# Own mixers of a hybrid decoder step: other places for the pooling product, the turned values, the scaled keys and two tanh

### Which function is being tuned?

```python
# B: gated delta rule, chunks of 64 in the reference
q = _l2norm(heads(q)) * (B_DK ** -0.5); k = _l2norm(heads(k)); v = heads(v)   # after conv and silu
gc = jnp.cumsum(g, axis=-1)
decay = jnp.exp(jnp.where(tri, gc[..., :, None] - gc[..., None, :], NEG_MASK))
kb, vb = k * beta[..., None], v * beta[..., None]
a_mat = jnp.tril(jnp.einsum('bhnid,bhnjd->bhnij', kb, k) * decay, -1)
t_mat = a_mat + jnp.eye(c)
u = triangular_solve(t_mat, vb); w = triangular_solve(t_mat, kb * jnp.exp(gc)[..., None])
qk = jnp.einsum('bhnid,bhnjd->bhnij', q, k) * decay
# C: HGRN2
a_mat = jnp.einsum('bhnic,bhnijc,bhnjc->bhnij', q, decay, k); intra = a_mat @ v
s = s * jnp.exp(gl_n)[..., None] + jnp.einsum('bhcd,bhce->bhde', kg_n, v_n)
# D: pooling, windows 2, 4, 8, 16
pooled = (means - x).reshape(b, l, D_GROUPS, D_GROUP_W)
y = jnp.einsum('blgc,gcd->blgd', pooled, pool_w) * pool_scale * silu(gate)
```

### What does the change do?

- `pT` moves from the buffer of `Am` to that of the gates, `sg`; GpSimd no longer waits for the pooling product before it writes `Am`.
- The pooling product goes into K's banks, which held the decay sums, and not into T; ScalarE's copy of it (`yD_ready`) reads K, and the first product z waits for that copy.
- The turn of B's values goes ahead of the decay sums' products on TensorE; it no longer waits for the copy of the pooling product.
- VectorE scales keys (`kbg`, `kend`) after each of the two decay sums, ahead of `At` and `W`; it makes `vb` after the first C take.
- C's state additions (`dSC`) go behind the first product z.
- ScalarE does the tanh of C's queries and of B's values ahead of the copies of pooled rows and of G; VectorE's steps on them go ahead of the suffix difference.

```diff
--- before.py
+++ after.py
@@ -2789,7 +2789,6 @@
         from_k, from_q, to_k, to_q = (earlier(n, 4, [OWN_UNITS, CHUNK]) for n in range(12, 16))
         At, W = from_k, from_q
         Am = sb("Am", [P, PRE_LEVELS, OWN_UNITS, CHUNK])
-        pT = Am[0:D, 0:4, :, :].rearrange("d t u n -> d t (u n)")
         X = io["rstd_row"][:, :, :].rearrange("p s t -> p (s t)").rearrange("p (u n) -> p u n", n=CHUNK)
         Y, Z, Mt = (sb(n, [P, OWN_UNITS, CHUNK]) for n in ("Y", "Z", "Mt"))
         kend, kbg = (earlier(n, 2, [OWN_UNITS, D]) for n in (4, 5))
@@ -2799,6 +2798,7 @@
         egl, eglC = sb("egl", [P, PAIRS, PER_TILE]), sb("eglC", [P, 2, OWN_CHUNKS])
         SB, SC = sb("SB", [P, OWN_CHUNKS + 1, 2, D]), sb("SC", [P, OWN_CHUNKS + 1, 2, D])
         sg = sb("sg", [P, NT, 3 * BW])
+        pT = sg[0:D, :, 0:4 * P]
 
         spans = [*(Am[:, k, :, :].rearrange("p u n -> p (u n)") for k in range(PRE_LEVELS)),
                  *(kt[:, :, :].rearrange("p t n -> p (t n)")[:, k * 512:(k + 1) * 512] for k in range(2)), sb("map", [P, 512])]
@@ -3000,25 +3000,26 @@
             need(pe, "squares_ready", 2)
             gram(0, 2)
 
+            need(pe, "silu_v")
+            need(pe, "kcT_ready")
+            for t in range(NT):
+                for n in range(2):
+                    last = nc.tensor.transpose(T[:, t, (2 + n) * P:(3 + n) * P], kvc[:, 4 + n, t * P:(t + 1) * P], ident[:, :])
+            done(last, "turn_ps")
+
             need(pe, "egl_ready", 2)
             for n, source in enumerate((from_k, from_q)):
                 need(pe, "from_ready", n + 1)
                 done(mm(K[:, n, :], same, source[:, :, :].rearrange("p u n -> p (u n)"), start=True, stop=True), "R_ps")
             done(gram(1, 0), "gram_ps")
 
-            need(pe, "kcT_ready")
+            need(pe, "pT_ready", NT)
+            need(pe, "decay_in", 2)
             for t in range(NT):
                 for g in range(4):
-                    to = BW + g * D
-                    last = mm(T[:, t, to:to + D], pT[:, t, g * P:(g + 1) * P], poolw[:, g, :], start=True, stop=True)
+                    to = t % 2 * BW + g * D
+                    last = mm(K[:, t // 2, to:to + D], pT[:, t, g * P:(g + 1) * P], poolw[:, g, :], start=True, stop=True)
             done(last, "poolw_ps")
-
-            need(pe, "silu_v")
-            need(pe, "yD_ready")
-            for t in range(NT):
-                for n in range(2):
-                    last = nc.tensor.transpose(T[:, t, (2 + n) * P:(3 + n) * P], kvc[:, 4 + n, t * P:(t + 1) * P], ident[:, :])
-            done(last, "turn_ps")
 
             def c_product(n):
 
@@ -3036,22 +3037,24 @@
 
             c_product(0)
 
-            need(pe, "kbg_ready")
-            need(pe, "kend_ready")
-            need(pe, "vb_ready", NT)
-            need(pe, "kg_ready")
-            for n, pair, odd in SPREAD:
-                t, c, ps, _ = place(n)
-                d, to = slice(odd * D, (odd + 1) * D), (2 * t + pair) * D
-                cols = slice((2 * pair + odd) * D, (2 * pair + odd + 1) * D)
-                last = mm(dSC[c][d, to:to + D], kg[ps, t, cols], rows[ps, t, R_CI:R_CI + BW][:, cols], start=True, stop=True)
-            done(last, "dSC_ps")
-
-            need(pe, "decay_in", 2)
+            need(pe, "yD_ready")
             for k in range(1, PRE_LEVELS):
                 need(pe, "am_ready", k + 1)
                 need(pe, "X_ready", k)
                 done(each_chunk(lambda u: K[:, 0, u * CHUNK:(u + 1) * CHUNK], Am[:, k, :, :], X), "z_ps")
+                if k == 1:
+
+                    need(pe, "kbg_ready")
+                    need(pe, "kend_ready")
+                    need(pe, "vb_ready", NT)
+                    need(pe, "kg_ready")
+                    for n, pair, odd in SPREAD:
+                        t, c, ps, _ = place(n)
+                        d, to = slice(odd * D, (odd + 1) * D), (2 * t + pair) * D
+                        cols = slice((2 * pair + odd) * D, (2 * pair + odd + 1) * D)
+                        last = mm(dSC[c][d, to:to + D], kg[ps, t, cols], rows[ps, t, R_CI:R_CI + BW][:, cols], start=True, stop=True)
+                    done(last, "dSC_ps")
+
                 need(pe, "z_ready", k)
                 need(pe, "Y_ready", k)
                 done(each_chunk(lambda u: K[:, 1, u * CHUNK:(u + 1) * CHUNK], Y, Z), "xz_ps")
@@ -3178,13 +3181,13 @@
             done(do(lab[:, :, :], lab[:, :, :], ACT.Ln, bias=ones[:, 0:1]), "lab_steps")
 
             done(do(kvc[:, 0:4, :], cv_qk, ACT.Tanh), "tanh_qk")
+            done(do(qcT[:, :, :], fm[:, 6:8, FM_LEAD:], ACT.Tanh, scale=0.5), "qc_tanh")
+            done(do(kvc[:, 4:6, :], cv_v, ACT.Tanh), "tanh_v")
             for n, t in enumerate(POOL_ORDER):
                 need(act, "pool_ps", n + 1)
                 done(do(pT[:, t, :], T[0:D, t, :], ACT.Copy), "pT_ready")
             need(act, "G_ps")
             done(do(G[:, :, :], K[:, :, :], ACT.Copy), "G_ready")
-            done(do(qcT[:, :, :], fm[:, 6:8, FM_LEAD:], ACT.Tanh, scale=0.5), "qc_tanh")
-            done(do(kvc[:, 4:6, :], cv_v, ACT.Tanh), "tanh_v")
             nc.scalar.preload_act_table_set("natural_log_exp_and_others")
             need(act, "lk_ready")
             done(do(kt[:, :, :], kt[:, :, :], ACT.Exp), "kt_ready")
@@ -3220,7 +3223,7 @@
                 done(do(decay[:, :, :], decay[:, :, :], ACT.Exp), "decay_ready")
             need(act, "poolw_ps")
             act.wait_ge(io["stored"]["raw_rows"], 16)
-            done(do(rows[:, :, R_DX:R_DX + BW], T[:, :, BW:], ACT.Copy), "yD_ready")
+            done(do(rows[:, :, R_DX:R_DX + BW], by_tile(K), ACT.Copy), "yD_ready")
             c_decay(1)
 
             need(act, "kx_ready")
@@ -3297,12 +3300,12 @@
             done(tt(gsel[:, :, :], over(gates[:, 0, :], PER_TILE), units(chunk_of), M), "gsel_ready")
             need(dve, "tanh_qk")
             done(stt(kvc[:, 0:4, :], kvc[:, 0:4, :], 1.0, cv_qk, A, M), "silu_qk")
-            need(dve, "suffix_ps")
-            done(tt(kg, by_tile(J[:, :, :]), rows[:, :, 0:BW], SUB), "kx_ready")
             need(dve, "qc_tanh")
             done(stt(qcT[:, :, :], qcT[:, :, :], 1.0, fm[:, 6:8, FM_LEAD:], A, M), "qc_ready")
             need(dve, "tanh_v")
             done(stt(kvc[:, 4:6, :], kvc[:, 4:6, :], 1.0, cv_v, A, M), "silu_v")
+            need(dve, "suffix_ps")
+            done(tt(kg, by_tile(J[:, :, :]), rows[:, :, 0:BW], SUB), "kx_ready")
 
 
             ts(pscale[:, :], pscale[:, :], 0.5, None, M).then_inc(weights_ready, 1)
@@ -3355,10 +3358,27 @@
                     done(tt(acc[:, :, :], acc[:, :, :], tmp[:, :, :], A), "acc_ready")
 
 
-            for n, (decay, to) in enumerate(((from_k, to_k), (from_q, to_q))):
+            def decay_sums(n):
+
+                decay, to = ((from_k, to_k), (from_q, to_q))[n]
                 need(dve, "R_ps", n + 1)
                 need(dve, "to_ready", n + 1)
                 done(tt(decay[:, :, :], by_unit(K[:, n, :]), to[:, :, :], A), "decay_in")
+
+            keys = T[:, :, 0:BW].rearrange("p t (h d) -> p t h d", h=H)
+
+            def scaled_keys(n, out, name):
+
+                for t in range(NT):
+                    ins = tt(out[:, t * H:(t + 1) * H, :], keys[:, t, :, :], over(factor[:, n, t * H:(t + 1) * H], D), M)
+                done(ins, name)
+
+            decay_sums(0)
+            need(dve, "factor_ready")
+            need(dve, "turn_ps")
+            scaled_keys(1, kbg, "kbg_ready")
+            decay_sums(1)
+            scaled_keys(2, kend, "kend_ready")
 
             need(dve, "gram_ps")
             for n, (out, name) in enumerate(((At, "At_ready"), (W, "W_ready"))):
@@ -3368,17 +3388,6 @@
                     src = J[:, odd, n * PAIRS * CHUNK:(n + 1) * PAIRS * CHUNK].rearrange("p (u n) -> p u n", n=CHUNK)
                     done(tt(out[:, us, :], src, out[:, us, :], M), name)
 
-            need(dve, "factor_ready")
-            need(dve, "turn_ps")
-            keys = T[:, :, 0:BW].rearrange("p t (h d) -> p t h d", h=H)
-            for n, out, name in ((1, kbg, "kbg_ready"), (2, kend, "kend_ready")):
-                for t in range(NT):
-                    ins = tt(out[:, t * H:(t + 1) * H, :], keys[:, t, :, :], over(factor[:, n, t * H:(t + 1) * H], D), M)
-                done(ins, name)
-            for t in range(NT):
-                by = factor[:, 0, t * H:(t + 1) * H].rearrange("p (a o) -> p a o", a=2)
-                done(tt(vb[:, t, :, :, :].rearrange("p o a d -> p a o d"),
-                        T[:, t, BW:].rearrange("p (a o d) -> p a o d", a=2, o=2), over(by, D), M), "vb_ready")
             def flip(out, in_, name):
 
                 done(V.transpose(out[:, :, :].rearrange("p u n -> p (u n)"),
@@ -3395,6 +3404,10 @@
             need(dve, "Y_ready")
             flip(X, Y, "X_ready")
             c_take(0)
+            for t in range(NT):
+                by = factor[:, 0, t * H:(t + 1) * H].rearrange("p (a o) -> p a o", a=2)
```

(3 more changed lines are left out.)

### What does the profiler show before the change?

The page is one execution under the profiler, slowest core; times in us unless marked ns, Lnnn a source line. Parts: engine busy times, 40 slices in busy tenths (PEclk is TensorE's granted clock), DMA queues, the critical chain, the costliest instruction groups (busy, mean ns, idle before and its releaser), DMA issues. The chain is left out here.

```text
span 1360.9 us, 46649 instructions; the slowest of 8 cores (1326.4 to 1360.9 us)
## 1 busy us (share of the span) xinstructions
PE 1189.4 (87%) x21075; PEld 1032.8 (76%) x21075; DVE 600.5 (44%) x1343; ACT 467.0 (34%) x994; POOL 280.2 (21%) x296
## 2 busy tenths in 40 slices
PE   2699899999999999999999999799976572899976
PEld 2688888889999999999999998567664562656744
DVE  3754454454353553544535320334135533626544
ACT  3634333443324333333343221322152220604522
POOL 0241243131240322312313100010003302200111
PEclk9898999899999999999999999899966565659859
DMA  7612112112202021021120215451000003823531
GB/s 204 177 41 64 34 34 64 34 34 64 49 34 79 13 69 50 34 79 42 41 79 3 68 42 147 118 178 60 4 5 4 7 4 86 297 80 111 182 103 64
DMA packets 76578, 98.08 MB, mean 72 GB/s; under 512 B 12771, under 2 KB 64329, under 8 KB 76246
## 3 DMA queue, kind: packets, MB, share of 16 engines
q1 hardware_dynamic: 72800, 89.72, 23.1%
q0 software_dynamic: 2272, 5.02, 1.0%
q10 hardware_dynamic: 1310, 0.37, 0.1%
HBM read 80.17 MB, written 15.48 MB: 70 GB/s over the span
## 5 line engine op out<-in xcount | busy, mean ns | idle before, releaser
L1660 PE MATMUL p_pj<-p_x_high,p_w_high 128*128 128x256 f32 x672 | 202.2, 301 | 24.7 <-DVE p_w_low L2057 24.2
L1660 PE MATMUL p_pj<-p_w_high,p_x_high 128*128 128x264 f32 (+3 forms) x704 | 220.5, 313 | 1.4 <-DVE p_w_low L2057 1.4
L1660 PE MATMUL p_pj<-p_w_low,p_x_high 128*128 128x264 f32 (+3 forms) x704 | 203.7, 289 | 0.1
L1660 PE MATMUL p_pj<-p_w_high,p_x_low 128*128 128x264 f32 (+3 forms) x704 | 203.3, 289 | 0.0
L1660 PE MATMUL p_pj<-p_x_high,p_w_low 128*128 128x256 f32 x672 | 190.3, 283 | 0.0
L1660 PE MATMUL p_pj<-p_x_low,p_w_high 128*128 128x256 f32 x672 | 190.2, 283 | 0.0
L1660 PEld LDWEIGHTS p_pj<-p_x_high,p_w_high 128*128 128x128 f32 x672 | 128.1, 191 | 28.3 <-issue 24.5
L1660 PEld LDWEIGHTS p_pj<-p_w_high,p_x_high 128*128 128x128 f32 (+1 forms) x704 | 132.3, 188 | 10.6 <-DVE p_w_low L2057 0.9
L1660 PEld LDWEIGHTS p_pj<-p_w_low,p_x_high 128*128 128x128 f32 (+1 forms) x704 | 132.8, 189 | 3.3
L1660 PEld LDWEIGHTS p_pj<-p_w_high,p_x_low 128*128 128x128 f32 (+1 forms) x704 | 132.9, 189 | 3.0 <-issue 0.2
L1660 PEld LDWEIGHTS p_pj<-p_x_low,p_w_high 128*128 128x128 f32 x672 | 128.5, 191 | 0.6
(11 more groups left out here) (653 smaller groups left out, 2382.3 us busy)
## 6 DMA issues: line engine op xcount, KB each, us to landing
p_x_raw<-in_x_fm SPq DMA_DIRECT2D x32, 512.0 KB, 6.7
p_x_rows<-in_x_rows SPq DMA_DIRECT2D x16, 1024.0 KB
work<-in_w_in SPq DMA_DIRECT2D x8, 1024.0 KB, 12.3
work<-in_w_in SPq DMA_DIRECT2D x12, 512.0 KB, 8.1
att_rows<-p_rows SPq DMA_DIRECT2D x20, 256.0 KB, 2.5
wo<-in_w_out SPq DMA_DIRECT2D x6, 512.0 KB, 5.6
c_kT<-att_rows SPq DMA_DIRECT2D x10, 256.0 KB, 4.6
work<-in_x_fm SPq DMA_DIRECT2D x2, 1024.0 KB, 9.5
```

What stands on the lines that cost most here:

```text
L1660: last = mm(out, lhs[a], rhs[b], start=start and n == 0, stop=stop and n == 2)
```

### What were the times without the change?

| what | before |
|---|---|
| time, median of 3 runs (lowest to highest) | 1358.0 us (1352.7 to 1365.49) |
| the profiled execution's own time | 1363.05 us |
| its span, slowest core (0) | 1360.9 us |
| span and granted TensorE clock, core 0 / core 2 | 1360.9 us at 0.891 / 1326.4 us at 0.923 |
| busy PE / VectorE / ScalarE / GpSimd | 87% / 44% / 34% / 21% of the span |
| PE's share in slices 30 to 33 (of 40, 34 us each) | 6, 5, 7, 2 tenths |
| granted clock in the same slices | 6, 5, 6, 5 tenths |

### What did the forecast say?

In a stretch of some 30 us no engine is full; TensorE waits for operands, set by program order. Terms 5.4 + 1.0 = 6.4 us of 1358.0, some 6 expected at the end: 1352 us, range 1345 to 1360 us.

### Did it help?

About level: a run takes 0.43% less time than it did.

| what | before | after |
|---|---|---|
| time, median of 20 runs | 1355.39 us | 1347.18 us |
| ratio after to before | | 0.9957, 95% interval 0.9939 to 0.9976 |
| the profiled execution's own time | 1363.05 us | 1354.19 us |
| its span, slowest core | 1360.9 us (core 0) | 1352.0 us (core 3) |
| busy PE / VectorE / ScalarE / GpSimd | 87 / 44 / 34 / 21% | 87 / 45 / 35 / 21% |

The ratio leaves out disturbed runs (one die held at a lower clock, or a time well above the others; the profiled execution before counts as one), so it is not quite the ratio of the two medians. It stands for 0.0043 x 1355.4 = 5.8 us, with the interval 3.3 to 8.3 us: faster, by about what was forecast, and by less than 1%.

What follows compares the result with a forecast made beforehand.

Steps and rivals of the forecast that it cites:

- The first term: ScalarE, before the table load: two tanh of 1.06 us each fall into earlier idle time, counted as 1.0 us, not 2.1.
- the flipped X would be there in time for z: Before the first z: masks wait only for At, at 1031.3; flipped X there by about 1034.6, z could start at 1035.3.
- z would take 3.8 us: TensorE's first z: takes some 3.8 us of the 4.5 to xz's start, ending at 1039.1.
- The forecast put xz 20.3 us behind the log-scale step: TensorE after z and the 4.0 us state additions: xz starts at 1043.1, not 1048.49, which is 5.4 us.
- all behind xz would shift as a whole: Behind xz: all is bound by TensorE and shifts as a whole by the 5.4 us; the barrier hands it on.
- The strongest way to the other side: Late At behind both scalings makes GpSimd, Y and X hold z back; slowest core's granted clock lower; time 1364 us.

### Why was the prediction right?

The prediction was 1352 us, 6 us below the 1358.0 us known then, with a range of 1345 to 1360 us. The time was 1347.18 us against 1355.39 us in runs taken together, and the ratio of 0.9957 is 5.8 us (3.3 to 8.3). Direction and size came out. The mechanism held but for two steps: z waited for X, and the second update of X was bound by VectorE. The terms were mis-sized in both directions, and that the sum fits is in part luck.

**The main cause is the new order around the first doubling step of B's inverse.** VectorE's flipped X (the inverse built so far, turned for TensorE) comes 6.1 us earlier, counted from the first log-scale step (19.19 to 13.05 us, medians of eight cores), since the pooling product's copy, the turned values, vb (B's scaled values) and part of the key scaling no longer stand in front of it. That is the order of the lines in the traces; how much each of these gave was not measured apart. And C's state additions now run behind the first product z, in time in which TensorE waited for operands before. The product xz then starts 4.9 us earlier and the second update of X 3.9 us earlier. With the two tanh put back in their old places all of this stayed (X updated at 23.4 us behind the log-scale step, 27.1 us before the change). The time with the tanh put back was 0.9976 of before (0.9946 to 1.0005), so this part alone is shown by the marks and not clear of zero in the time. Neither half does all of it alone. With the state additions put back in front of z, the update came at 25.5 us, so 2.3 of the 3.9 us were gone and the early X alone kept 1.6. With the additions moved behind z in the kernel before, where X was still late, the update came at 29.4 us, later than the 27.1 us before, and the ratio of the time was 1.0022 (0.999 to 1.0054).

**The first term, 1.0 us for two tanh moved ahead of the wait for G (the cumulative sums), was too small.** I reasoned that of 2.1 us TensorE's turns and sums would hide the rest. Counted from the end of TensorE's products for G, the first log-scale step came 1.3 us earlier on cores that were still at the lower clock level there, and 1.75 us on the others (9.7 us before, 8.4 and 7.95 us after; 8.1 to 8.8 us on the slower cores with this part alone). I had read one core, the slowest, which was of the first kind. Whether it reaches the end was not shown: with this part alone the ratio was 0.9998 (0.996 to 1.0035), which fits 1.3 to 1.75 us as well as nothing.

**That the flipped X would be there in time for z was wrong.** I had expected it by 1034.6 us of the trace before, 0.7 us ahead of the end of the C product that z follows; counted from the log-scale step these are 11.8 and 12.5 us. Measured were 13.8 us for the flipped X and 10.6 us for the C product, which took 1.5 us and not 2.4. So TensorE waited for the flipped X on every core, 1.8 to 3.5 us long. VectorE's pair of C operand products took 3.50 us where it had taken 1.29, and its subtraction for Y 1.76 instead of 0.69, because GpSimd's masks now start at the same moment. With GpSimd made to wait for the pooling product, the pair took 1.28 us. On the slowest core before, the masks ended at 1032.94 + 6.20 = 1039.14 us, and the pair began at 1039.63; so the durations in the kernel before held only because GpSimd had worked beside VectorE operations that read PSUM and one SBUF operand. The Trainium skill, SBUF — State Buffer, section "Who interferes with whom", states that "A DVE instruction with two SBUF inputs contends with a GpSimd instruction that reads SBUF". By that rule the C operand products and Y contend and the key scaling, which reads PSUM, does not, and the trace agrees. The C operand products and Y grew as said. The eight key scalings took 2.75 us beside GpSimd's masks before, and 2.81 us (1.40 + 1.41) beside GpSimd's differences in the changed kernel.

**That z would take 3.8 us was wrong the other way.** It took 1.93 us: the hole in its stream was gone, and TensorE had waited ahead of it. The 3.8 us and the 4.0 us for the additions were read on one core, the slowest before, which had a hole in each; the other seven had 2.4 to 3.4 us for z and 1.8 to 2.3 us for the additions. In the changed kernel the additions took 3.2 us in the median, with their hole. The late X and the short z nearly cancel, and that is luck: making the C operand products later brought X 2.1 us forward, but z and the additions took 1.8 us longer, and xz came only 0.3 us earlier (time ratio 0.9945, 0.9914 to 0.9976, no difference from the change). The forecast put xz 20.3 us behind the log-scale step, 5.4 us earlier than the 25.7 us of that slowest core. It came at 19.05 us, which is 6.6 us earlier than on that core and 4.9 us earlier than the 23.9 us of the eight cores' median before.

**That all behind xz would shift as a whole was too simple.** Of the 4.9 us at xz, 3.9 arrive at the second update of X. There VectorE is the new limit: eight steps of C's state, 4.03 us, begin when the additions are done, and the update of X stands behind them in VectorE's program, 3.95 us behind their start on the eight cores' median; before, it waited for xz. At the barrier 3.2 us are left, with a spread of 3 to 5 us among the cores; two kernels with the same order there, before and before with the tanh moved, differed by 2.4 us in this mark. With the 1.3 to 1.75 us of the tanh that makes 4.5 to 5.0 us, inside the measured 3.3 to 8.3.

The strongest way to the other side was that At (the masks' input) comes late behind both scalings, so that X holds z back and eats the gain, while the slowest core draws a lower granted clock. X did hold z back, but not for At: GpSimd began the masks 7.85 us behind the log-scale step, ahead of the 8.5 us that I had put down for At, and at once behind its work before. What cost the time was the two engines side by side. The hole that z had before was gone behind the wait, and the lower clock did not come (0.906 on the slowest core of the profiled execution, 0.891 before).

### What carries over to other kernels?

When a program order is changed, sum the operand's way and the engine's way to the join separately: an engine block moved behind a product pays only if the product's operand is there. Here the early operand alone brought 1.6 of 3.9 us at the second update of X, and the moved block alone made that update 2.3 us later. Before a GpSimd operation is freed to start earlier, look at which VectorE operations it will then run beside: two products with both inputs in SBUF took 3.50 us beside it and 1.29 us alone. A step that ends a wait earlier may only uncover the next limit, here a stream of small matmuls with holes of its own, so read the start of the join, not of the step.

### What did the runs show of the hardware?

**Holes 128 matmuls apart.** In the stretches of 32x32 and 64x32 products TensorE stops, mostly for 0.6 to 2.1 us (median 1.6 us over the eight cores of all eight kernels, from 8 to 110 us behind the log-scale step), with nothing to wait for that the profile shows, again and again behind some 128 matmuls: in the lines of the kernel with the additions in front, 98 and 30 in z, 98 and 30 in xz. 128 matmuls and their 128 weight loads are 256 instructions. A block in front of which TensorE had waited over 3 us has no hole (z behind 3.32 us: 1.93 us; the additions behind 3.79 us: 2.25 us; z behind 5.39 us: 1.93 us), with one exception: on core 0 of the kernel before with the additions moved alone, z had waited 4.58 us and still had a hole of 1.74 us behind its 100th matmul, the 128th since the hole before. On one core a block behind 1.20 us had a shortened hole. The Trainium skill, Runtime: NRT & Kernel Launch, section "Instruction fetch mechanics", says that an engine's instruction memory is refilled in blocks of 256 instructions and calls the cost of crossing one mostly hidden. The spacing agrees, the price does not, if these holes are that cost: the median one was 1.6 us. That they are is argued from the spacing alone; no run isolated it.

**The clock at the start of the stage sets as much as the whole change.** Busy time by stretches of core 3 and core 0 in the changed kernel (us, then busy us and instructions of each engine, granted clock, share of the DMA engines, GB/s). The first memset of the own mixers is at 996.26 on core 3 and 984.32 on core 0.

```profile
core 3: us, PE busy (x) PEld busy (x) DVE busy (x) ACT busy (x) POOL busy (x), PEclk, DMA share, GB/s
984.30:991.80 7.50, 7.50 (x34) 5.93 (x32) 0.00 (x0) 0.69 (x1) 0.00 (x0) 1.00 0.00 0
991.80:998.80 7.00, 0.27 (x2) 0.00 (x0) 0.27 (x4) 1.96 (x2) 0.51 (x1) 0.71 0.09 23
998.80:1004.30 5.50, 5.13 (x33) 5.16 (x33) 1.82 (x2) 5.40 (x7) 0.00 (x0) 0.50 0.01 3
1004.30:1010.30 6.00, 6.00 (x34) 4.57 (x32) 5.57 (x7) 4.59 (x6) 0.00 (x0) 0.50 0.00 0
1010.30:1016.30 6.00, 6.00 (x27) 5.65 (x27) 0.00 (x0) 2.47 (x3) 0.69 (x1) 0.59 0.00 0
1016.30:1022.30 6.00, 5.56 (x166) 5.00 (x165) 4.36 (x6) 5.19 (x6) 1.34 (x2) 1.00 0.02 4
```

```profile
core 0: us, PE busy (x) PEld busy (x) DVE busy (x) ACT busy (x) POOL busy (x), PEclk, DMA share, GB/s
972.30:979.80 7.50, 7.50 (x34) 5.98 (x32) 0.00 (x0) 0.69 (x1) 0.00 (x0) 1.00 0.00 0
979.80:986.80 7.00, 0.30 (x2) 0.00 (x0) 0.27 (x4) 1.90 (x2) 0.51 (x1) 0.84 0.09 23
986.80:992.30 5.50, 5.07 (x37) 5.10 (x38) 1.77 (x2) 5.40 (x7) 0.00 (x0) 0.58 0.01 3
992.30:998.30 6.00, 6.00 (x51) 5.11 (x50) 5.62 (x7) 5.83 (x8) 0.00 (x0) 1.00 0.00 0
```

Both cores come out of the projection at a granted clock of 1.00, which is 2.4 GHz, both idle TensorE for nearly the whole stretch around the start of the stage, and both drop to 0.50, 1.2 GHz. Core 0 is back at 1.00 some 7 us behind the first memset (0.58 is its mean in the stretch in which it comes back), core 3 only some 19 us behind it (0.59 is its mean in the stretch that ends there), with the same program and TensorE busy for 92% of the time or more in both, from 2.5 us behind the first memset until the clock was back. The log-scale step came at 26.55 us on core 3 and at 21.17 us on core 0: 5.4 us, nearly the change's own 5.8. So a comparison of two single cores' timelines says nothing of this stage's start, unless both are at the same level.
